# Sparse attention of a two-block transformer: one dense tile a unit or a pair of units

## The diff under test

The loop of stage 10 goes by 16 pairs of units instead of 32 units. In each step TensorE does the transposes of both units, the scores of the next pair, one dense tile, then the values of both units, key block by key block with the two halves in turn (they write rows 0 to 63 and 64 to 127 of the same bank). ScalarE begins a step by reading out the previous step's dense tile, and VectorE by the gate product of the previous step where that tile was one of `w_proj_b`. VectorE masks both units of the next pair, then normalises both. The rounds of eight are dealt out anew over steps 0 to 9, and the last gate product comes after the loop. The number of tiles, of rounds and of products is the same.

```diff
-UNIT_ROUNDS = {**{u: ((2, 1), (3, 1)) for u in range(6)}, 6: ((2, 1),), 7: ((2, 1),),
-               **{u: ((3, 2),) for u in (8, 10, 12, 14)}, 17: ((3, 1),), 20: ((3, 1),)}
-FILL = {**{u: ("gb", u) for u in range(8)}, **{8 + 2 * n: ("ga", 4 + n) for n in range(4)},
-        17: ("pb", 0), 20: ("pb", 1), 24: ("pb", 2), 28: ("pb", 3)}
-SIGMOIDS_AT = 10
+PAIR_ROUNDS = {**{n: ((2, 2), (3, 1)) for n in range(4)}, **{n: ((3, 2),) for n in range(4, 10)}}
+FILL = {**{n: ("gb", n) for n in range(8)}, **{8 + n: ("ga", 4 + n) for n in range(4)},
+        **{12 + n: ("pb", n) for n in range(4)}}
+SIGMOIDS_AT = 9
+SPARSE_PAIRS = 16
@@ ScalarE
-            for u in range(32):
-                n = P * (SPARSE_UNITS[u][2] + 1)
-                act.wait_ge(t_done, k.up(t_done))
-                if u >= 2:
-                    act.wait_ge(o_done, k.up(o_done))
-                copy(ds_PT[:, u % 2, 0:n], ps[:, 6 + u % 2, 0:n]).then_inc(pt_done, 1)
-                if u < 30:
-                    exps(u + 2)
-                if u in FILL:
-                    prep()
-                if u % 8 == 1 and u > 1:
-                    act.wait_ge(o_done, k.at(o_done))
-                    out_hi(u // 8 - 1)
-                if u - 1 in FILL and FILL[u - 1][0] != "pb":
-                    ...
-                    copy(mb[:, n, :] if kind == "gb" else gate_a(n), ps[:, FILL_NO[u - 1] % 2, :]).then_inc(read_out, 1)
-                if u == SIGMOIDS_AT:
+            for step in range(SPARSE_PAIRS):
+                if step and FILL[step - 1][0] != "pb":
+                    kind, n = FILL[step - 1]
+                    act.wait_ge(tile_done, TILES0[10] + FILL_NO[step - 1] + 1)
+                    copy(mb[:, n, :] if kind == "gb" else gate_a(n), ps[:, FILL_NO[step - 1] % 2, :])\
+                        .then_inc(read_out, 1)
+                if step:
+                    act.wait_ge(o_done, k.up(o_done, 2))
+                for u in (2 * step, 2 * step + 1):
+                    n = P * (SPARSE_UNITS[u][2] + 1)
+                    act.wait_ge(t_done, k.up(t_done))
+                    copy(ds_PT[:, u % 2, 0:n], ps[:, 6 + u % 2, 0:n]).then_inc(pt_done, 1)
+                if step + 1 < SPARSE_PAIRS:
+                    exps(2 * step + 2)
+                    exps(2 * step + 3)
+                prep()
+                if step % 4 == 0 and step:
+                    out_hi(step // 4 - 1)
+                if step == SIGMOIDS_AT:
                     act.wait_ge(read_out, k.at(read_out))
                     for m in range(4):
                         act.activation(mb[:, 2 * m:2 * m + 2, :], mb[:, 2 * m:2 * m + 2, :], ACT.Sigmoid)\
@@ VectorE, end of stage 9
                     normalise(0)
+                    normalise(1)
@@ VectorE, stage 10
-            for u in range(32):
-                if u < 31:
-                    normalise(u + 1)
-                if u < 30:
-                    masked(u + 2)
-                if u in FILL:
-                    prep()
-                if u % 8 == 1 and u > 1:
-                    out_lo(u // 8 - 1)
-                if u - 1 in FILL and FILL[u - 1][0] == "pb":
-                    gate(u - 1)
-                for b, rounds in UNIT_ROUNDS.get(u, ()):
+            for step in range(SPARSE_PAIRS):
+                first = 2 * step + 2
+                if step and FILL[step - 1][0] == "pb":
+                    gate(step - 1)
+                if step + 1 < SPARSE_PAIRS:
+                    masked(first)
+                    masked(first + 1)
+                prep()
+                if step + 1 < SPARSE_PAIRS:
+                    normalise(first)
+                    normalise(first + 1)
+                if step % 4 == 0 and step:
+                    out_lo(step // 4 - 1)
+                for b, rounds in PAIR_ROUNDS.get(step, ()):
                     for _ in range(rounds):
                         top_eight(allowed(b))
...
+            gate(SPARSE_PAIRS - 1)
             out_lo(3)
@@ TensorE
-            for u in range(33):
-                if u < 32:
-                    b = SPARSE_UNITS[u][2]
+            for step in range(SPARSE_PAIRS):
+                both = [(u, *SPARSE_UNITS[u]) for u in (2 * step, 2 * step + 1)]
+                for u, _, _, b in both:
                     pe.wait_ge(p_done, k.up(p_done))
                     for kb in range(b + 1):
                         mm = pe.transpose(ps[:, 6 + u % 2, kb * P:(kb + 1) * P],
                                           ds_P[:, u % 2, kb * P:(kb + 1) * P], ident)
                     mm.then_inc(t_done, 1)
-                if u < 30 and u % 2 == 0:
-                    two_scores(u + 2)
-                if u in FILL:
-                    fill(u)
-                if u:
-
-                    c, half, b = SPARSE_UNITS[u - 1]
-                    rows = slice(HEAD * half, HEAD * half + HEAD)
-                    pe.wait_ge(pt_done, k.up(pt_done))
-                    if u % 8 == 1 and b >= 2:
-                        pe.wait_ge(split_lo, values + b - 1)
-                    for kb in range(b + 1):
+                if step + 1 < SPARSE_PAIRS:
+                    two_scores(2 * step + 2)
+                fill(step)
+                pe.wait_ge(pt_done, k.up(pt_done, 2))
+                if step % 4 == 0 and b >= 2:
+                    pe.wait_ge(split_lo, values + b - 1)
+                for kb in range(b + 1):
+                    for u, c, half, _ in both:
+                        rows = slice(HEAD * half, HEAD * half + HEAD)
                         mm = pe.matmul(ps[rows, 2 + b % 2, c * P:(c + 1) * P],
                                        ds_kvi[:, 2, kb * P + rows.start:kb * P + rows.stop],
-                                       ds_PT[:, (u - 1) % 2, kb * P:(kb + 1) * P], start=kb == 0, stop=kb == b)
-                    mm.then_inc(o_done, 1)
+                                       ds_PT[:, u % 2, kb * P:(kb + 1) * P], start=kb == 0, stop=kb == b,
+                                       skip_group_check=True)
+                        if kb == b:
+                            mm.then_inc(o_done, 1)
```

More of the change, by code:

```diff
@@ L142 @@
 TOP_ROUNDS = {**{s: 1 for s in range(-2, 6)}, **{s: 2 for s in range(6, 10)}}
-UNIT_ROUNDS = {**{u: ((2, 1), (3, 1)) for u in range(6)}, 6: ((2, 1),), 7: ((2, 1),),
-               **{u: ((3, 2),) for u in (8, 10, 12, 14)}, 17: ((3, 1),), 20: ((3, 1),)}
-FILL = {**{u: ("gb", u) for u in range(8)}, **{8 + 2 * n: ("ga", 4 + n) for n in range(4)},
-        17: ("pb", 0), 20: ("pb", 1), 24: ("pb", 2), 28: ("pb", 3)}
-FILL_NO = {u: n for n, u in enumerate(FILL)}
-SIGMOIDS_AT = 10
+PAIR_ROUNDS = {**{n: ((2, 2), (3, 1)) for n in range(4)}, **{n: ((3, 2),) for n in range(4, 10)}}
+FILL = {**{n: ("gb", n) for n in range(8)}, **{8 + n: ("ga", 4 + n) for n in range(4)},
+        **{12 + n: ("pb", n) for n in range(4)}}
+FILL_NO = {step: n for n, step in enumerate(FILL)}
+SIGMOIDS_AT = 9
+SPARSE_PAIRS = 16
 RAW_TILES = 3
@@ L1050, in out_hi @@
                 k.up(split_hi)
-            for u in range(32):
-                n = P * (SPARSE_UNITS[u][2] + 1)
-                act.wait_ge(t_done, k.up(t_done))
-                if u >= 2:
-                    act.wait_ge(o_done, k.up(o_done))
-                copy(ds_PT[:, u % 2, 0:n], ps[:, 6 + u % 2, 0:n]).then_inc(pt_done, 1)
-                k.up(pt_done)
-                if u < 30:
-                    exps(u + 2)
-                if u in FILL:
-                    prep()
-                    k.up(tile_done)
-                if u % 8 == 1 and u > 1:
-                    act.wait_ge(o_done, k.at(o_done))
-                    out_hi(u // 8 - 1)
-                if u - 1 in FILL and FILL[u - 1][0] != "pb":
-                    kind, n = FILL[u - 1]
-                    act.wait_ge(tile_done, TILES0[10] + FILL_NO[u - 1] + 1)
-                    copy(mb[:, n, :] if kind == "gb" else gate_a(n), ps[:, FILL_NO[u - 1] % 2, :]).then_inc(read_out, 1)
-                    k.up(read_out)
-                if u == SIGMOIDS_AT:
+            for step in range(SPARSE_PAIRS):
[4 more added lines that the diff above has]
+                        .then_inc(read_out, 1)
+                    k.up(read_out)
+                if step:
[4 more added lines that the diff above has]
+                    copy(ds_PT[:, u % 2, 0:n], ps[:, 6 + u % 2, 0:n]).then_inc(pt_done, 1)
+                    k.up(pt_done)
+                if step + 1 < SPARSE_PAIRS:
+                    exps(2 * step + 2)
+                    exps(2 * step + 3)
+                prep()
+                k.up(tile_done)
+                if step % 4 == 0 and step:
+                    out_hi(step // 4 - 1)
+                if step == SIGMOIDS_AT:
                     act.wait_ge(read_out, k.at(read_out))
@@ L1682, in _, with gate @@
             begin(k, 10)
-            def gate(u):
-                m = FILL[u][1]
-                dve.wait_ge(tile_done, TILES0[10] + FILL_NO[u] + 1)
+            def gate(step):
+                m = FILL[step][1]
```

(45 more changed lines are left out.)

## The program it belongs to

```python
(aq, ak, av, iq, ik, iw, mx, mv, mi, mf, mo, ga, gb) = split_columns(h @ w_in[l])
ya = dsa_attention(q, k, v, iq, ik, iw)
yb = mlstm_branch(mx, mv, mi, mf, mo, ...)
merged = sigmoid(ga) * (ya @ w_proj_a[l]) + sigmoid(gb) * (yb @ w_proj_b[l])
x = x + merged @ w_out[l]

def block(args):                      # dsa_attention, 128 queries
    logits = einsum('bqhd,bsd->bqhs', iq_blk, ik)
    score = einsum('bqhs,bqh->bqs', relu(logits), iw_blk) * idx_scale
    score = where(allowed, score, -inf)          # keys up to the end of the query's chunk of 64
    top_s, top_i = lax.top_k(score, k_sel)       # k_sel = 128
    s = einsum('bqgrd,bqkgd->bqgrk', q_blk, k[top_i]) * att_scale
    p = softmax(s)
    return einsum('bqgrk,bqkgd->bqgrd', p, v[top_i])
```

## The kernel as it stood

| | |
|---|---|
| time, median of 3 | 1843.95 us (1839.39 to 1844.42) |
| profiled execution | 1843.47 us, span 1841.5 us, granted clock 0.993 |
| PE busy | 1798.7 us, 98% |
| ACT busy | 1131.8 us, 61% |
| DVE busy | 898.1 us, 49% |
| chain that ended last | PE 81%, DVE 12%, ACT 4%, issue 2%, DMA 1% |
| stage 10 on TensorE, by the chain | 1269.66 us (first transpose) to 1411.23 us (end of the last values): 141.6 us |

### Its profile

How to read it: one execution, slowest core, us unless ns; L and a number is a source line. 1 busy time by engine, 2 the same in 40 slices (tenths; PEclk the granted TensorE clock), 3 DMA queues, 4 the chain that set the end, 5 groups by cost and what they waited for, 6 DMA issues and landing times.

```text
span 1841.5 us, 24265 instructions
## 1 busy us (share of the span) xinstructions
PE 1798.7 (98%) x8915; PEld 1423.7 (77%) x8915; DVE 898.1 (49%) x1588; ACT 1131.8 (61%) x1548; POOL 314.7 (17%) x409
## 2 busy tenths in 40 slices
PE   6999999999999999999999999999999999999999
PEld 4777677777787788888888876767766888888887
DVE  5999657657648663222221165696554432222100
ACT  5776758666666676566544575666565565566443
POOL 1222011322322011111111111001100111111111
PEclk9999999999999999999999999999999999999999
DMA  8899688766666587887899965546643988888897
GB/s 238 187 213 195 171 201 208 155 156 141 151 147 143 134 210 183 195 196 179 204 210 227 236 164 138 123 118 141 163 115 93 216 188 199 194 195 192 201 214 192
DMA packets 94039, 328.05 MB, mean 178 GB/s; under 512 B 12416, under 2 KB 12544, under 8 KB 93184
## 3 DMA queue, kind: packets, MB, share of 16 engines
q0 software_dynamic: 47440, 158.36, 46.6%
q1 hardware_dynamic: 43920, 157.57, 26.7%
q10 hardware_dynamic: 2592, 10.94, 1.6%
HBM read 162.45 MB, written 6.29 MB: 92 GB/s over the span
## 4 chain that ended last, share of the span: by engine, by line
PE 81%; DVE 12%; ACT 4%; issue 2%; DMA 1%; ACTq 0%; DVEq 0%
PE ps L1772 69%; DVE cv_acc L1323 3%; DVE tmp L1323 3%; PE ps L1789 2%; PE ps L1847 2%; PE ps L2042 1%; PE ps L2054 1%; DMA w_lo<-w_raw 1%; PE ps L2295 1%; PE ps L2083 1%; PE ps L1808 1%; PE ps L2010 1%; DVE ds_P L1564 0%; PE ps L2200 0%; ACT w_hi L555 0%
## 5 line engine op out<-in xcount | busy, mean ns | idle before, releaser
L1772 PE MATMUL ps<-H_hi,w_hi 128*128 128x512 f32 x1272 | 511.6, 402 | 8.4 <-DMA w_lo<-w_raw 6.3
L1772 PE MATMUL ps<-H_lo,w_hi 128*128 128x512 f32 x1272 | 497.6, 391 | 0.0
L1772 PE MATMUL ps<-H_hi,w_lo 128*128 128x512 f32 x1272 | 497.5, 391 | 0.0
L490 POOL DMA_DIRECT2D w_lo<-w_raw x289 | 249.5, 863 | 1396.9 <-ACT w_lo L569 1363.7
L555 ACT ACTIVATE w_hi<-w_raw 128x1024 fp32r<-128x1024 f32 x292 | 306.7, 1050 | 112.6 <-PE ps L1772 111.7
L569 ACT ACTIVATE w_lo<-w_raw 128x1024 fp32r<-128x1024 f32 x292 | 305.1, 1045 | 0.0
L1772 PEld LDWEIGHTS ps<-H_hi,w_hi 128*128 128x128 f32 x1272 | 240.4, 189 | 68.1 <-issue 14.6
L1772 PEld LDWEIGHTS ps<-H_lo,w_hi 128*128 128x128 f32 x1272 | 240.3, 189 | 55.6 <-issue 7.0
L1772 PEld LDWEIGHTS ps<-H_hi,w_lo 128*128 128x128 f32 x1272 | 240.0, 189 | 50.4
L1177 DVE SCALAR_TENSOR_TENSOR X<-ps,X 128x512 f32<-128x512 f32 (+1 forms) x36 | 27.0, 751 | 255.4 <-PE ps L1772 246.3
L1772 PE MATMUL ps<-mid_hi,w_lo 128*128 128x512 f32 x352 | 137.1, 389 | 0.0
(11 more groups left out here) (375 smaller groups left out, 2712.3 us busy)
## 6 DMA issues: line engine op xcount, KB each, us to landing
w_raw<-weights SPq DMA_DIRECT2D x292, 512.0 KB, 4.6
w_lo<-w_raw POOLq DMA_DIRECT2D x289, 512.0 KB, 5.4
cv_yl<-cv_a POOLq DMA_DIRECT2D x8, 256.0 KB, 3.3
pl_P<-spill ACTq DMA_DIRECT2D x1, 2048.0 KB, 7.8
spill<-X ACTq DMA_DIRECT2D x8, 256.0 KB, 5.2
X<-spill ACTq DMA_DIRECT2D x2, 1024.0 KB, 5.7
out<-X SPq DMA_DIRECT2D x8, 256.0 KB, 5.6
at_C<-cv_Y POOLq DMA_DIRECT2D x7, 256.0 KB, 8.4
```

Of the source, the lines that this page charges most:

```text
L490: pool.dma_start(w_lo[:, u, :], w_raw[:, u, :], accum_op=ALU.add).then_inc(lo_landed[u], 16)
L1772: mm = pe.matmul(ps[:, bank, :], w, x, start=first and n == 0 and q == 0, stop=last and n == len(blocks) - 1 and q == 2, skip_group_check= ...
```

## On the chip

Faster: a run takes 0.94% less time than it did.

The changed kernel takes 1824.34 us (median of 4, 1820.88 to 1826.4) against 1841.67 us before, measured together: a ratio of 0.9906, 95% interval 0.989 to 0.9922, or 17.3 us less. The profiled execution took 1826.4 us, its span is 1824.4 us.

The account below looks back on a forecast made before the run. TensorE was taken to bound the stage: sixteen steps of 8.69 us, 139 us, less 4.5 us fixed costs and 6 us column halves, give 128 to 129 us, 13 less; so 1831 us, range 1823 to 1841 us.

Parts of the forecast that it names:

- TensorE's own work as the bound: Sparse attention stage: TensorE's work sets the time, each pair's chain running under a 5.67 us dense tile; sixteen steps 139 us.
- ScalarE's sigmoids hide: Stage 10: ScalarE's sigmoids should hide under a dense tile, or nearly; no size given.
- Fixed costs of groups: Stage 10: both units' transposes, and values, side by side save some 0.14 us twice a step, 4.5 us.
- Column halves: Values of stage 10, 160 passes taking 17.6 us: halves running side by side save 6 of a possible 8.8 us.
- The sum: Stage 10: sixteen steps of TensorE work, 139 us, less 4.5 and 6 us, give 128 to 129 us.
- VectorE as the pace: Early steps: VectorE's work overruns ten steps by 1.5 us each, about 1846 us; chances 0.18 same, 0.07 slower overall.

## Review

### Why the prediction was right, and where its sizes were off

**The main cause.** The gain of 17.3 us lies wholly in the sparse attention stage (143.03 to 125.73 us), and its largest part is that the value products of the two units of a pair run side by side on the two column halves of TensorE: each product has 64 output rows, and one unit writes rows 0 to 63 of a bank, the other rows 64 to 127. With both units' values sent to the same half, and nothing else changed, the stage is 8.45 us longer, sixteen passes (eight products, each of which shows as two passes in the trace) taking 1.89 us instead of 1.02. Another 4.3 us is busy time that TensorE saved without the halves, and 4.6 us is idle time of TensorE that went. The three add up to 17.3 us. That the 4.3 us come from fewer, longer groups of transposes and values is read from the traces (two groups of four transposes took 0.60 us each, one of eight takes 1.02), not tested by a run. The Trainium skill, "TensorEngine Tiling (Array Packing)", Tiling Modes, says that different tiles of the array can load weights and multiply in parallel. The same page of the Trainium skill, Theoretical Speedup, gives at most two times for a dimension of up to 64. The factor of 1.85 here (1.89 / 1.02) agrees with both.

**TensorE's own work as the bound: right.** The prediction summed TensorE's work and took for granted that each pair's chain (scores, softmax, transposes) fits under one dense tile of 5.67 us. In the changed kernel TensorE is idle only for the last 1.49 us of the stage. ScalarE's sigmoids hide, as forecast. This holds with a tile in every step: with pairs and the tiles at their old places TensorE was idle for 9.1 us.

**Fixed costs of groups: right in size.** A saving of 0.14 us twice a step, 4.5 us in all, was forecast for transposes and values done in one group instead of two; 4.3 us were found in busy time that the halves do not explain.

**Column halves: right in kind, too small.** The prediction counted 6 of a possible 8.8 us, from the scores, whose row halves already cost half as much a pass. The runs gave 8.5: nearly all. This is the term that was mis-sized most, by 2.5 us. The sum was 128 to 129 us from the first transpose to the end of the values, and 124.24 us were measured, some 4.2 less. On the chain of the changed kernel 2.7 of the 4.2 us lie in the values (11.2 us, four times 0.37 + 0.59 + 0.81 + 1.02, instead of 13.8). Another 1.0 lies in the scores (11.4 instead of 12.4): the sum counted sixteen pairs of scores, but the first pair's stand ahead of the stage, and those of block 3 take 1.06 us instead of 1.13. Another 0.5 lies in the transposes (11.0 instead of 11.5). So the gain was 17.3 us where 13 were forecast, and the measured time of 1824.34 us lies near the lower end of the range (1823 to 1841 us).

**VectorE as the pace: did not happen.** The feared case, about 1846 us, was that VectorE's search rounds, maskings and normalisings overrun the early steps. VectorE was busy 23.94 of 27.39 us in the first four steps, 87%, and TensorE 27.39 of 27.39. There is little room left, but it was enough.

**What spreading the tiles does.** With the tiles spread by units alone, without pairs, the kernel took 1.0007 of its former time (0.9995 to 1.0019). With pairs but the tiles at their old places it took 0.9976 (0.9966 to 0.9986), and the stage was 10.7 us longer than with both. So neither part alone brings most of the gain. In a step without a tile the pair's chain lies open: in one of them TensorE stood for 2.96 of 6.30 us. In the run with the spread tiles alone, a dense tile also waited 2.0 us in all for VectorE's gate product; in the changed kernel, which does that product first in a step, no such wait is left. That this order removed it was not run by itself.

### What to carry to other kernels

Two products that use half of TensorE's columns each cost little more than one if they write opposite halves and stand close together in the program (sixteen passes on both halves took the 1.02 us of eight on one). Taking them in turn is safest. A group of transposes costs less when it is not broken up (1.02 us for eight, 0.60 for four). Before crediting a reordering with hidden waits, take TensorE's idle time in the stage: it bounds what hiding alone can give (4.6 us here), and whatever exceeds it must come from busy time. A pipeline by pairs needs filling work in every step; the same spreading was worth 10.7 us of the stage with pairs and 0.7 without.

### What the runs showed of the hardware that was not expected

Two column halves overlap even when their products do not take turns, but only so far. With the values of a pair done unit by unit, four passes of one half followed by four of the other cost as little as in turn (0.59 us, against 1.02 with all eight on one half). Of six and six, 0.39 us was saved against one half alone (1.07 against 1.46), of eight and eight 0.38 us (1.51 against 1.89): at 0.11 us a pass, three to four passes of one half run beside the other's, and no more. The trace of that run shows them in the middle of a group of sixteen, where 6 passes are in flight within 0.1 us, against 3 early and 4 late in it (values alone: us, TensorE busy (passes), weight loads busy (loads), clock, DMA share, GB/s):

```profile
1365.10:1365.20 0.10, 0.10 (x3) 0.10 (x2) 1.00 0.00 0
1365.40:1365.50 0.10, 0.10 (x6) 0.10 (x4) 1.00 0.00 0
...
1365.90:1366.00 0.10, 0.10 (x4) 0.10 (x2) 1.00 1.23 246
```

In the Trainium skill, "TensorE: Matmul & The Clock Gate", Part 3, matmuls start and end strictly in program order. If one half's second pass had to wait for its first and the other half could start only after the last of them, one pass at most would overlap; the measured three to four do not fit that, and the measurement decides. How the engine chooses among waiting passes is not shown.

In the run by pairs with the tiles at their old places, so without a tile in every step, TensorE was busy 1.07 of 3.10 us, and in the next 3.10 us its granted clock was 0.51, the lower of its two levels (1.2 against 2.4 GHz). Four transposes took 1.11 us there instead of 0.60, and four passes of scores 2.01 instead of 1.06 (us from the start, us, L2349 transposes, L2265 scores, L1781 dense tile):

```profile
1374.09 1.11 PE ps L2349 x4
1375.20 2.01 PE ps L2265 x4
1377.21 5.67 PE ps L1781 x24
```

The dense tile behind them took its usual 5.67 us. Behind an earlier gap, the one of 2.96 us, the granted clock was 0.82 over 7 us, and the dense tile itself took 6.83 us:

```profile
1361.08 6.83 PE ps L1781 x24
...
1361.00:1368.00 7.00, 7.00 (x28) 5.46 (x28) 4.56 (x16) 3.32 (x6) 0.52 (x1) 0.82 0.01 2
```

In the whole stage TensorE's busy time was 3.1 us above that of the changed kernel, so the gaps cost more than their length.
